# Filling products in planned TensorE waits, a new order at the end, split casts and other load times in the planner

**Profiler page.** One profiled execution on the slowest core, in us unless ns is written; L12 is line 12 of the kernel. 1 busy time (PEld: TensorE's weight loads), 2 busy tenths in 40 slices (PEclk: granted clock), 3 DMA queues, 4 the chain that ended last, 5 costly groups with the idle time before them and its releaser, 6 DMA issues.

```text
span 1273.1 us, 20138 instructions; the slowest of 8 cores (1241.9 to 1273.1 us)
## 1 busy us (share of the span) xinstructions
PE 1224.9 (96%) x7108; PEld 657.3 (52%) x7108; DVE 733.3 (58%) x1226; ACT 421.3 (33%) x961; POOL 96.6 (8%) x150
## 2 busy tenths in 40 slices
PE   2899999999999999999999999999999999999995
PEld 1665665555555555555555545545445544544553
DVE  3457876666666543333233476666656656655886
ACT  4477876431111332111111255511121121122443
POOL 3004443300000000000000000000000000000000
PEclk9799999999999999999999999999999999999998
DMA  9930101525335321111222800122220330033222
GB/s 226 242 101 1 51 2 34 117 59 103 72 65 119 67 34 34 33 34 33 46 52 59 292 2 1 22 62 44 39 53 1 67 63 5 1 66 67 92 108 85
DMA packets 16026, 84.42 MB, mean 66 GB/s; under 512 B 2112, under 2 KB 2208, under 8 KB 10288
## 3 DMA queue, kind: packets, MB, share of 16 engines
q0 software_dynamic: 8784, 58.76, 23.2%
q1 hardware_dynamic: 6992, 24.03, 5.2%
q10 hardware_dynamic: 144, 0.26, 0.1%
HBM read 124.40 MB, written 8.91 MB: 105 GB/s over the span
## 4 chain that ended last, share of the span: by engine, by line
PE 92%; DMA 4%; DVE 1%; issue 1%; ACT 1%; POOL 1%; POOLq 0%; DVEq 0%; ACTq 0%
PE psf L481 90%; DMA wsl_a<-w_ada 2%; PE psf L491 2%; DMA wsl_a<-w_conv 1%; DMA wsl_a<-w 1%; ACT Bt_a L426 0%; DVE Bt_a L474 0%; ACT tmp_a L426 0%; DVE h32T_a L436 0%; DVE S_a L448 0%; POOL xb_a L560 0%; DVE tmp_a L433 0%; POOL wsl_a L527 0%; POOL S_bf_a L442 0%; ACT on_a L426 0%
## 5 line engine op out<-in xcount | busy, mean ns | idle before, releaser
L481 PE MATMUL psf<-hT_a,wsl_a 128*128 128x384 bf16 (+1 forms) x3488 | 664.9, 347 | 2.3 <-DMA wsl_a<-w_conv 1.3
L481 PEld LDWEIGHTS psf<-hT_a,wsl_a 128*128 128x128 bf16 x3488 | 340.3, 98 | 298.2 <-issue 7.3
L426 ACT ACTIVATE tmp_a<-psf 128x512 f32<-128x512 f32 (+1 forms) x280 | 149.0, 533 | 547.0 <-PE psf L481 521.8
L481 PE MATMUL psf<-wsl_a,aT_a 128*128 128x512 bf16 (+1 forms) x1096 | 238.8, 378 | 3.0 <-DVE aT_a L433 1.5
L481 PEld LDWEIGHTS psf<-wsl_a,aT_a 128*128 128x128 bf16 x1096 | 107.0, 98 | 129.9 <-issue 5.0
L433 DVE TENSOR_TENSOR aT_a<-tmp_a 128x384 bf16<-128x384 f32 (+1 forms) x160 | 97.1, 610 | 113.0 <-ACT tmp_a L426 108.4
L433 DVE TENSOR_TENSOR tmp_a<-tmp_a,psf 128x384 f32<-128x384 f32 (+1 forms) x80 | 48.6, 607 | 158.7 <-ACT tmp_a L426 158.7
L433 DVE TENSOR_TENSOR x_a<-x_a,tmp_a 128x512 f32<-128x512 f32 x171 | 117.6, 688 | 18.1 <-DVE tmp_a L433 3.5
L433 DVE TENSOR_TENSOR tmp_a<-psf,g2b_a 128x512 f32<-128x512 f32 (+1 forms) x137 | 94.0, 686 | 32.5 <-PE psf L481 31.6
L442 POOL TENSOR_SCALAR S_bf_a<-S_a,dec 128x256 bf16<-128x256 f32 x64 | 58.8, 936 | 127.7 <-DVE S_a L448 127.7
L481 PE MATMUL psf<-ogT_a,wsl_a 128*128 128x384 bf16 (+1 forms) x320 | 65.4, 347 | 0.0
(11 more groups left out here) (153 smaller groups left out, 876.5 us busy)
## 6 DMA issues: line engine op xcount, KB each, us to landing
wsl_a<-w POOLq DMA_DIRECT2D x16, 1024.0 KB, 9.8
wsl_a<-w_ada POOLq DMA_DIRECT2D x12, 1024.0 KB, 11.1
x_a<-x_cur SPq DMA_DIRECT2D x17, 512.0 KB, 6.2
wsl_a<-w_merge POOLq DMA_DIRECT2D x8, 1024.0 KB, 9.0
out<-x_a SPq DMA_DIRECT2D x16, 512.0 KB, 2.7
wsl_a<-w_conv POOLq DMA_DIRECT2D x8, 768.0 KB, 7.1
xb_a<-x_cur SPq DMA_DIRECT2D x9, 512.0 KB, 4.5
xb_a<-x_cur POOLq DMA_DIRECT2D x8, 512.0 KB, 19.5
```

Of the source, the lines that this page charges most:

```text
L426: P.op("act", lambda e: e.activation(out=out, in_=in_, func=func, **kw), r, w, cost=0.19 + 0.00083 * size(in_) + (0.2 if "accum_out" in kw ...
L481: ins = e.matmul(out=o, lhsT=l, rhs=rh, start=st, stop=sp_)
```

**Old kernel.**

| what | value |
|---|---|
| measured time, median of 3 runs | 1274.42 us |
| profiled execution, its own time | 1274.64 us |
| its span, slowest core (core 2) | 1273.1 us |
| spans of cores 0, 2, 4, 6 | 1269.0, 1273.1, 1270.2, 1269.1 us |
| spans of cores 1, 3, 5, 7 | 1242.2, 1243.6, 1241.9, 1243.1 us |
| busy TensorE, VectorE, ScalarE | 1224.9, 733.3, 421.3 us |
| TensorE busy in 15 to 60 us | 31.8 of 45 us, granted clock 0.77 from 30 to 60 us |
| casts of the key weights | ScalarE 7 of 8 slices, 30.05 to 33.79 us; VectorE 1, 0.43 us |
| loads of 1024 KB, issue to landing (page) | 9.0 to 11.1 us median |

**Reference program.**

```python
mod = silu(c) @ w_ada + b_ada            # six vectors of shift, scale and gate
h = modulate(rmsnorm(x, norm1_w), shift1, scale1)
q, k, v, g, lr, cb, cc, cx, ga, gb = split(h @ w_in)
o = gla_chunked(q, k, v, log_sigmoid(lr @ w_gate_up + b_gate) / 16)
y_a = (rmsnorm(o) * silu(g)) @ w_proj_a
y_b = (cb * causal_depthwise_conv(cc * cx, conv_w)) @ w_proj_b
x = x + gate1 * ((sigmoid(ga) * y_a + sigmoid(gb) * y_b) @ w_out)
h2 = modulate(rmsnorm(x, norm2_w), shift2, scale2)
x = x + gate2 * (square(relu(h2 @ w_mlp1)) @ w_mlp2)
out = rmsnorm(x, final_norm_w)           # x: (4, 4096, 1024) float32
```

**Modification.** Five things change. The planner's costs of large loads are others. Where the plan has TensorE idle for more than about 1.6 us before an operation that writes a fresh PSUM bank, products of two constant tiles are emitted into that bank ahead of the operation, 0.2155 us each in the count, 1 us short of the planned wait. The casts of the key and query weights are put on fixed engines. The last block of the second-to-last `w2` stage moves behind the last `w1` stage, and the final scaling of the second-to-last 128 rows is made to follow the last addition of the last 128. In the last quarter of the MLP the squaring may go to ScalarE.

```diff
-        bus = 6.0
+        bus = 5.0
@@ schedule
-            order.append((i, engs.index(e)))
+            idle = 0.0 if dma is not None else st - free[e]
+            order.append((i, engs.index(e), idle))
...
                     bus = max(bus, st + 1.0) + cost
-                    end = bus + 1.0
+                    end = bus + (3.0 if cost < 2.0 else 0.5)
...
+    def emit_all(self, order, fill):
+        for i, c, idle in order:
             engs, fns, reads, writes, dma, _ = self.ops[i]
+            n = int((idle - 1.0) / 0.2155)
+            if engs[c] == "pe" and n > 2 and self.cnt["pe"]:
+                bank = [k for k in writes if k[0] == "bank" and k not in reads]
+                if bank:
+                    self.emit("pe", lambda e, b=bank[0][1], n=n: fill(e, b, n), ["ident", "smask"], bank[0:1], None)
             self.emit(engs[c], fns[c], reads, writes, dma)
...
@@ rec_load, load32, xload
-cost=5.8 * n / 4096)      # 1024 KB weight loads
+cost=6.1 * n / 4096)
-cost=5.2)                 # float32 key and query weights
+cost=6.1)
-cost=1.9)                 # 512 KB blocks of x
+cost=1.55)
@@ cast
-                    AV(wsl[j % NW].t[:, kc * 512:(kc + 1) * 512], w32.t[:, kc, :],
-                       w32.k((kc * 512, 512)) + [("free", j % NW)], [keys[1 + kc]])
+                    if name == "q" or kc % 3:
+                        V(lambda e, o=o, i_=i_: e.tensor_copy(out=o, in_=i_), o, rd, wr, each=0.00045)
+                    else:
+                        A(o, i_, AF.Copy, rd, wr)
@@ w1_stage
+                        if qd == 3 and t > 0:
+                            P.op(("act", "dve"), (lambda e: e.activation(out=o, in_=r_[:, 0:w], func=AF.Square),
+                                                  lambda e: e.tensor_tensor(out=o, in0=r_[:, 0:w], in1=r_[:, 0:w], op=ALU.mult)),
+                                 rk, a_.k((mb * 512, w)), cost=(0.19 + 0.00083 * w, 0.13 + 0.00109 * w))
+                        else:
+                            Vtt(o, r_[:, 0:w], r_[:, 0:w], ALU.mult, rk, a_.k((mb * 512, w)))
@@ final_norm
+                    more = x1k(NS - 1, 1) if s == NS - 2 else []
                     Vstt(x1v(s), x1v(s), rstd[:, c:c + 1], fnw.t[:, :], ALU.mult, ALU.mult,
-                         x1k(s) + [("rstd", c)] + fnw.k(), x1k(s))
+                         x1k(s) + [("rstd", c)] + fnw.k() + more, x1k(s))
@@ the end
-            weave(w1_stage(*todo1.pop(0)), w2_stage(*todo2.pop(0)))
+            before = w2_stage(*todo2.pop(0))
+            weave(w1_stage(*todo1.pop(0)), before[:-1])
+            run(before[-1:])
             run(w2_stage(*todo2.pop(0)))
...
+        def fill(e, b, n):
+            for _ in range(n):
+                ins = e.matmul(out=psf[b][:, :], lhsT=ident[:, :], rhs=smask[:, :], start=True, stop=True)
+            return ins
```

More of the change, by code:

```diff
@@ L172, in schedule @@
         return order, place
-    def emit_all(self, order):
-        for i, c in order:
+    def emit_all(self, order, fill):
+        for i, c, idle in order:
             engs, fns, reads, writes, dma, _ = self.ops[i]
+            n = int((idle - 1.0) / 0.2155)
[3 more added lines that the diff above has]
+                    self.emit("pe", lambda e, b=bank[0][1], n=n: fill(e, b, n), ["ident", "smask"], bank[0:1], None)
             self.emit(engs[c], fns[c], reads, writes, dma)
@@ L526, in rec_load @@
                 src, dst = W[name][i], wsl[j % NW].t[:, 0:n]
-                P.op("pool", lambda e: e.dma_start(out=dst, in_=src), list(after), [("w", j % NW)], dma=f"w{j % NW}", cost=5.8 * n / 4096)
+                P.op("pool", lambda e: e.dma_start(out=dst, in_=src), list(after), [("w", j % NW)], dma=f"w{j % NW}", cost=6.1 * n / 4096)
             def cast(name):
@@ L533, in cast @@
                 for kc in range(8):
-                    AV(wsl[j % NW].t[:, kc * 512:(kc + 1) * 512], w32.t[:, kc, :],
-                       w32.k((kc * 512, 512)) + [("free", j % NW)], [keys[1 + kc]])
+                    o, i_ = wsl[j % NW].t[:, kc * 512:(kc + 1) * 512], w32.t[:, kc, :]
+                    rd, wr = w32.k((kc * 512, 512)) + [("free", j % NW)], [keys[1 + kc]]
+                    if name == "q" or kc % 3:
+                        V(lambda e, o=o, i_=i_: e.tensor_copy(out=o, in_=i_), o, rd, wr, each=0.00045)
+                    else:
+                        A(o, i_, AF.Copy, rd, wr)
                 return keys
@@ L560, in xload @@
                     P.op(eng, lambda e, s=s: e.dma_start(out=xb.t[:, s, :], in_=src[T.s0 + s]), list(after),
-                         xb.k((s * 1024, 1024)), dma=(f"x{s}" if eng == "sp" else f"p{s}"), cost=1.9)
+                         xb.k((s * 1024, 1024)), dma=(f"x{s}" if eng == "sp" else f"p{s}"), cost=1.55)
             P.op("sp", lambda e: e.dma_start(out=cst[:, :], in_=consts_d), [], ["cst"], dma="c0")
@@ L569, in load32 @@
                 P.op("pool", lambda e: e.dma_start(out=dst.t[:, :, :].rearrange("p k c -> p (k c)"), in_=W[name][0]),
-                     [], dst.k(), dma=sem, cost=5.2)
+                     [], dst.k(), dma=sem, cost=6.1)
             rec_load(0)
@@ L1322, in record @@
             for s in range(NS):
-                P.op("sp", lambda e, s=s: e.dma_start(out=x1v(s), in_=x_cur[s]), [], x1k(s), dma=f"x{s}", cost=1.9)
+                P.op("sp", lambda e, s=s: e.dma_start(out=x1v(s), in_=x_cur[s]), [], x1k(s), dma=f"x{s}", cost=1.55)
             wo = [use("o", n) for n in range(2)]
@@ L1391, in f @@
                             flush()
-                        Vtt(a_.t[:, mb, 0:w], r_[:, 0:w], r_[:, 0:w], ALU.mult, rk, a_.k((mb * 512, w)))
+                        o = a_.t[:, mb, 0:w]
+                        if qd == 3 and t > 0:
[4 more added lines that the diff above has]
+                            Vtt(o, r_[:, 0:w], r_[:, 0:w], ALU.mult, rk, a_.k((mb * 512, w)))
                         if t == NT - 1 and mb == 7:
@@ L1513, in build_nc @@
             record(P, place, first)
-            P.emit_all(order)
+            P.emit_all(order, fill)
             progs.append(P)
```

**After the run.** The kernel needs nearly the same time, 0.3% less.

| | before | after |
|---|---|---|
| median of 8 runs each | 1273.16 us | 1269.12 us |
| ratio, 95% interval | | 0.997, 0.9959 to 0.9982 |
| spans of cores 0, 2, 4, 6 | 1269.0, 1273.1, 1270.2, 1269.1 us | 1266.9, 1264.7, 1266.5, 1265.6 us |
| TensorE waits for the first weights of the second MLP product, same cores | 0.5, 1.5, 1.0, 1.6 us | none |
| last store, issue to landing, core 0 | 3.0 us | 5.3 us |

The time is smaller and inside the range. The medians count every run, the ratios only runs in the chip's faster state. Where the time went is clearest from fixed points of TensorE's stream, as means over cores 0, 2, 4 and 6 in the profiled execution of every kernel.

The account below looks back on a forecast made before the run. TensorE, busy for 96% of the span, was the bound, so gains could come only from its stalls or lower-clock matmuls: 2.6 + 2.5 + 1.5 + 1.1 - 0.6 - 1.0 = 6.1 us, giving 1268.3 us, range 1262 to 1274.

Parts of the forecast that it names:

- Keys first, so that the fourth conditioning product starts at 41.2 us: Start: key matmuls run inside TensorE's wait for the third conditioning load; the fourth product starts when its load lands, 2.6 us gained.
- Fills hold TensorE's clock at its upper level: Start: filling matmuls keep the clock up for the first float32 products; with the gate product, 2.5 us gained.
- The stall of 1.5 us at the end is filled: End: a deferred row block of the second product fills TensorE's 1.51 us stall for the last squared block; 1.5 us gained.
- The scaling behind the last addition: End: the 1.28 us scaling moves behind the last addition, 1.1 us gained; VectorE, nearly full, gives about 0.6 us back.
- The middle is level: Between start and end: apart from the cost of fills planned where the chip has no stall, no change.
- Fills where the chip has no stall cost 1 us: Fills planned where the chip has no stall: perhaps 1 us lost in all.
- 5.1 us for the start: Start: the gains from key matmuls run earlier, 2.6 us, and from fills holding the clock, 2.5 us, taken together.

**Why the prediction came out right in time and direction, and where its terms were off.**

The prediction was 1268.3 us from 1274.4 us, a gain of 6.1 us, as a sum of six terms. Measured were 1269.12 us from 1273.16 us, a gain of 4.0 us. **The main cause: a better order of the work takes about 6 us out before the last store is issued, 3.3 us of it in the MLP, where two waits of TensorE are gone, and slower landing of the last stores gives 1.8 us back.** Of the rest, 1.5 us are gained between the first query product and the merge stage, 0.9 us at the start and 0.8 us behind the last product. In the profiled executions the last store went out at 1259.8 us instead of 1266.0 us (means of the four long cores), and the span ended 6.1 us after it instead of 4.3 us.

- *Keys first, so that the fourth conditioning product starts at 41.2 us: 2.6 us.* Mis-sized. It started at 42.77 us on the same core instead of 43.87 us, still waiting 1.39 us for its weights: 1.1 us, and 1.8 us in the mean of the four long cores. I had taken 5.5 us from one landing to the next; where TensorE waited for both loads, in the run with the casts on either engine as before, the products started 6.4 us apart (36.03 and 42.39 us), with the DMA engines at a share of 1.00. The limit there was the load, not TensorE's order: in that run the keys ran behind the third product again, and the fourth still started at 42.39 us. That kernel took 1268.73 us, no more than the changed one, but not because the casts are worth nothing: it reached the merge stage 0.6 to 1.7 us later and landed its stores 1.4 us sooner.
- *Fills hold TensorE's clock at its upper level: 2.5 us.* This step failed. They hold it while TensorE waits (granted clock 1.00 instead of 0.72 from 30 to 42 us), but from 42 to 54 us, after one-column products and short waits, it is 0.57 with and without them, and the first 16 float32 products took 2.6 to 3.7 us on the four long cores. Before the change it was 2.0 to 3.7 us. Without any fill the kernel took 1267.87 us, no more than with them; its first query product came 0.6 to 1.5 us later than in five executions with the same start and fills, and its last stores landed 1.4 us sooner. In the Trainium skill, "TensorE: Matmul & The Clock Gate", section "What's actually happening", the clock follows how busy the array has been recently. The trace agrees: 1.00 in the stretch with the fills, 0.57 in the next. The prediction missed that next stretch, with its one-column products and short waits.
- *The stall of 1.5 us at the end is filled.* This held: no wait is left in the last 14 us of TensorE, and with the old order a gap of 2.2 us came back, and from the output projection on the kernel took 1.2 us longer. The squaring could go to ScalarE in both, so the deferred row block did it; what the squaring on ScalarE is worth by itself was not tested.
- *The scaling behind the last addition: 1.1 us, less 0.6 us for a full VectorE.* The step looked only at VectorE. There the order is worth 1.2 us to the issue of the last store. But the 512 KB store of the same rows then runs directly ahead of the last two, which land in 4.8 and 5.3 us instead of 2.6 and 3.0 us. With the scaling put back ahead of the addition they landed in 2.7 and 3.1 us, and from the start of the last product to the end of the span it took 12.0 us instead of 12.6 us. So in this build the term has the wrong sign: the new place of the scaling costs 0.6 us. That does not hold of the place alone. Two builds with the scaling at the new place, one without fills and one without the forced wait, landed the last stores in 3.5 to 3.9 us and took 11.1 and 11.2 us over the same stretch, 0.8 to 0.9 us less than with the scaling ahead, where the prediction has a net 0.5 us. In the Trainium skill, "DMA: Bandwidth & Descriptors", section "Issuing engines are not separate DMA queues", transfers issued by several engines share the same 16 DMA engines and interleave. The landing times, 4.8 and 5.3 us behind the 512 KB store and 2.7 and 3.1 us without it there, agree.
- *The middle is level.* Wrong, in the kernel's favour; the prediction gave no reason for it. The plan by the new load costs does the transposes ahead of the second MLP product, and the wait of 0.5 to 1.6 us for its weights is gone; from the first query product at 64 us to the merge stage it is 1.5 us shorter as well (which waits went there was not traced). With the old costs the wait was back, the MLP took 1.3 us longer and the other stretch 2.2 us. That did not show in the total of that run (1269.2 us), since the output projection, start, tail and landing were shorter by 2.8 to 3.3 us together, 1.4 us of it the landing.
- *Fills where the chip has no stall cost 1 us.* No such cost appeared in TensorE's stream. The program with fills lands its stores 1.4 us later than the one without, although both have the same end. Other programs with fills land as soon as the one without, so fills as such do not cost it. In the changed kernel three packets that load instructions move from 1.5 to 3.0 us after the issue of the last store, with 1.5 us of packet time, and one with 0.3 us in the builds that land sooner. That is a likely reason which no run tests; the cause stays open. Of the 3.3 us in the MLP, the wait (1.2 us in the mean) and the stall (1.5 us) account for 2.7 us; the other 0.6 us were not traced. Put back one at a time, the two cost the MLP 1.3 and 2.2 us.

So the stall at the end was seen rightly, but the nearness of the time is partly luck. The terms that were too large (5.1 us for the start, of which 0.9 to 1.4 us arrived by the first query product) and the loss at the landing that had no term were partly met by a gain in the middle that had none either. And the kernel before measured 1.3 us less than the time that the forecast started from, so the time is 0.8 us off while the gain is 2.1 us off.

**What to carry to other kernels.**

Before counting an earlier start of some product as a gain, look at when its data lands: at a start with full DMA engines the next load sets the step, and a better order ahead of it is spare. Follow the end past the last instruction to the landing of the last store, and ask what other store a reordering puts directly ahead of it. Compare kernels by fixed points of the bottleneck's stream, because a total can stay level while three stretches change by more than a microsecond each.

**What the hardware showed unexpectedly.**

The same 256 KB store landed in 2.6 to 2.8 us with the store before it out of the way, in 3.4 to 3.6 us or in 4.7 to 4.8 us with it ahead, and which of the last two it was depended on the program: the changed kernel gave 4.7 to 4.8 us in two separate measurements on all four long cores. The slow landings go with packets that load instructions: three of them, with 1.5 us of packet time, moved between 1.5 and 3.0 us after the issue, against one with 0.3 us where the store landed in 3.4 to 3.6 us. And a TensorE that is counted busy for 9.8 of 12 us ran at a granted clock of 0.57, in a stretch that begins with one-column products and short waits.
